# One-layer hybrid encoder step: where the MLP weights are cast, and when the position bias is made

## What was changed

The sixteen MLP weight blocks are cast from fp32 to bf16 once, from memory to memory, by sixteen DMAs queued behind the projection weights; every ring load of every pass then reads `w_s`, and the first sixteen wait for their cast. The weights are no longer laid out by block in the input: the kernel slices the plain matrices, so a source row is 2 KB (1.5 KB for `win`) where it was 16 KB for a partition of an MLP block. The write-backs are gone. The first loads of `table`, `oh` and x go ahead of the projection weights, the norm gain `gmix` and the round trip of the bias ahead of the small constants, and the x rows of pass 1 behind `Hrev`. The bias matmuls become a step T of TensorE and VectorE that stands just ahead of the first scores instead of ahead of K.

```diff
@@ Plan: order of the steps
-        self.now = 60.0
+        self.now = 25.0
...
-        if kind in ("K", "q", "V", "kv"):
+        if kind == "T":
+            self.put("dve", end, "T")
+        elif kind in ("K", "q", "V", "kv"):
...
+                if p == 0:
+                    self.later(first - 0.1, 2.0, "T")
...
         for n in range(16 * self.NP):
-            at = 22.0 + n if n < 4 else self.slot_free[n - 4] + 0.2
-            self.put("pool", at, "W", n)
-            if 16 <= n < 24 or 40 <= n < 48:
-                self.put("pool", min(at + 12.0, self.slot_free[n]), "WB", n)
+            self.put("pool", 40.0 + n if n < 4 else self.slot_free[n - 4] + 0.2, "W", n)
@@ build: inputs
-    win_d = din("win", [6, 128, 8, 384])
-    wout_d = din("wout", [128, 8, D])
-    wup_d = din("wup", [8, 128, 8, 512])
-    wdn_d = din("wdn", [8, 128, 8, 512])
+    win_d = din("win", [D, 2304])
+    wout_d = din("wout", [D, D])
+    wup_d = din("wup", [D, D_FF])
+    wdn_d = din("wdn", [D_FF, D])
@@ TensorE
             def tables():
-                e.wait_ge(*on("table"))
-                e.wait_ge(*on("oh"))
-                out = take("gv", ("gvb",))
-                e.matmul(out[0:8, 0:GLEN + 1], lhsT=table[:], rhs=ohs, start=True, stop=True).then_inc(*did("gv"))
                 e.wait_ge(*on("hrev"))
...
             def K(p):
-                if p == 0:
-                    tables()
...
+            e.wait_ge(*on("table"))
+            e.wait_ge(*on("oh"))
+            line = take("gv", ("gvb",))
+            e.matmul(line[0:8, 0:GLEN + 1], lhsT=table[:], rhs=ohs, start=True, stop=True).then_inc(*did("gv"))
@@ ScalarE and VectorE: the wait for the small constants moves from the start into the first use
             def ct(p, j):
                 e.wait_ge(*on("cu", (p, j)))
+                e.wait_ge(*on("small"))
...
-            e.wait_ge(*on("small"))
...
@@ VectorE
-            e.wait_ge(*on("small"))
+            e.wait_ge(*on("gmix"))
...
             for step in plan.order["dve"]:
-                if first and not (step[0] == "A" and step[1] == 0):
-                    tables()
-                    first = False
                 go[step[0]](*step[1:])
@@ GpSimd
             def init():
-                e.dma_start(out=WIN[:, 0], in_=win_d[0]).then_inc(*did("win0", None, 16))
+                e.wait_ge(*on("oh"))
+                def win(i):
+                    return win_d[:, 384 * i:384 * i + 384].rearrange("(k p) c -> p k c", p=128)
+
+                e.dma_start(out=WIN[:, 0], in_=win(0)).then_inc(*did("win0", None, 16))
...
-                e.dma_start(out=WOUT[:], in_=wout_d).then_inc(*did("wout", None, 16))
+                for c in range(2):
+                    e.dma_start(out=WOUT[:, :, 512 * c:512 * c + 512], in_=wout_d[:, 512 * c:512 * c + 512].rearrange(
+                        "(k p) c -> p k c", p=128)).then_inc(*did("wout", None, 16))
+                for i in range(16):
+                    ph, r = i // 8, i % 8
+                    if r < 4:
+                        src = wup_d[:, (ph * 4 + r) * 512:(ph * 4 + r) * 512 + 512]
+                    else:
+                        half, part = (r - 4) // 2, r % 2
+                        f0 = ph * 2048 + part * 1024
+                        src = wdn_d[f0:f0 + 1024, half * 512:half * 512 + 512]
+                    e.dma_start(out=w_s[i], in_=src.rearrange("(k p) c -> p k c", p=128)).then_inc(*did("cs%d" % i, None, 16))
 
             def W(n):
                 i = n % 16
-                ph, r = i // 8, i % 8
-                src = wup_d[ph * 4 + r] if r < 4 else wdn_d[ph * 4 + r - 4]
...
-                    if m in kept:
-                        e.wait_ge(*on("wb%d" % (m % 4), m))
-                e.dma_start(out=ring[n % 4][:], in_=src if n < 32 or 40 <= n < 48 else w_s[i]).then_inc(
-                    *did("w%d" % (n % 4), n, 16))
-
-            kept = set(range(16, 24)) | set(range(40, 48))
-
-            def WB(n):
-                e.wait_ge(*on("w%d" % (n % 4), n))
-                e.dma_start(out=w_s[n % 16], in_=ring[n % 4][:]).then_inc(*did("wb%d" % (n % 4), n, 16))
+                if n < 16:
+                    e.wait_ge(*on("cs%d" % n))
+                e.dma_start(out=ring[n % 4][:], in_=w_s[i]).then_inc(*did("w%d" % (n % 4), n, 16))
@@ SyncE
             def init():
+                e.dma_start(out=table[:], in_=table_d).then_inc(*did("table", None, 16))
+                e.dma_start(out=ohs, in_=oh_d).then_inc(*did("oh", None, 16))
                 for s in (3, 0, 1, 2):
                     n = {a: c for a, _, c in plan.norm_subs(0)}[s]
                     e.dma_start(out=xh[0][s][0:n, :], in_=x_rows(0, s)).then_inc(*did("xi0%d" % s, 0, 16))
-                e.dma_start(out=table[:], in_=table_d).then_inc(*did("table", None, 16))
-                e.dma_start(out=ohs, in_=oh_d).then_inc(*did("oh", None, 16))
+                e.dma_start(out=gmix[:], in_=gmix_d.partition_broadcast(128)).then_inc(*did("gmix", None, 16))
+                e.wait_ge(*on("gvb"))
+                e.dma_start(out=gscr, in_=gvb).then_inc(*did("gscr", None, 16))
...
-                for s in range(4):
-                    e.dma_start(out=xh[1][s][:], in_=x_rows(1, s)).then_inc(*did("xi1%d" % s, 1, 16))
 
             def tables():
-                e.wait_ge(*on("gvb"))
-                e.dma_start(out=gscr, in_=gvb).then_inc(*did("gscr", None, 16))
                 e.wait_ge(*on("gscr"))
                 e.dma_start(out=Hrev, in_=bass.AP(gscr.tensor, 0, [[1, 128], [GLEN + 1, 8], [1, 256]])).then_inc(
                     *did("hrev", None, 16))
+                for s in range(4):
+                    e.dma_start(out=xh[1][s][:], in_=x_rows(1, s)).then_inc(*did("xi1%d" % s, 1, 16))
...
             init()
-            tables()
...
                 if first and not (step[0] == "A" and step[1] == 0):
+                    tables()
                     cache()
```

More of the change, by code:

```diff
@@ L718, in dn @@
                 ins.then_inc(*did("dn", (q, ph, half, s)))
-            go = dict(K=K, q=q, V=V, kv=kv, c=c, u=u, b=b, zc=zc, S=S, PV=PV, M=M, Z=Z, OC=OC, OA=OA, up=up, dn=dn)
+            e.wait_ge(*on("table"))
+            e.wait_ge(*on("oh"))
+            line = take("gv", ("gvb",))
+            e.matmul(line[0:8, 0:GLEN + 1], lhsT=table[:], rhs=ohs, start=True, stop=True).then_inc(*did("gv"))
+            go = dict(T=tables, K=K, q=q, V=V, kv=kv, c=c, u=u, b=b, zc=zc, S=S, PV=PV, M=M, Z=Z, OC=OC, OA=OA, up=up, dn=dn)
             for step in plan.order["pe"]:
@@ L1062, in dve_program @@
             e.tensor_copy(out=gvb, in_=bank[bank_of["gv"]][0:8, 0:GLEN + 1]).then_inc(*did("gvb"))
-            e.wait_ge(*on("small"))
-            go = dict(A=A, G=G_, J=J, cu=cu, c2=c2, mx=mx, nr=nr, ya=ya, hc=hc, ha=ha, sq=sq_, da=da)
-            first = True
+            e.wait_ge(*on("gmix"))
+            go = dict(A=A, G=G_, J=J, T=tables, cu=cu, c2=c2, mx=mx, nr=nr, ya=ya, hc=hc, ha=ha, sq=sq_, da=da)
             for step in plan.order["dve"]:
-                if first and not (step[0] == "A" and step[1] == 0):
-                    tables()
-                    first = False
                 go[step[0]](*step[1:])
@@ L1074, in init @@
             def init():
-                e.dma_start(out=WIN[:, 0], in_=win_d[0]).then_inc(*did("win0", None, 16))
+                e.wait_ge(*on("oh"))
+                def win(i):
+                    return win_d[:, 384 * i:384 * i + 384].rearrange("(k p) c -> p k c", p=128)
+                e.dma_start(out=WIN[:, 0], in_=win(0)).then_inc(*did("win0", None, 16))
                 e.dma_start(out=mir, in_=mir_d).then_inc(*did("mir", None, 16))
-                e.dma_start(out=WIN[:, 1], in_=win_d[1]).then_inc(*did("win1", None, 16))
+                e.dma_start(out=WIN[:, 1], in_=win(1)).then_inc(*did("win1", None, 16))
                 e.wait_ge(*on("zero"))
@@ L1083, in init @@
                 for i in range(2, 6):
-                    e.dma_start(out=WIN[:, i], in_=win_d[i]).then_inc(*did("win%d" % i, None, 16))
-                e.dma_start(out=WOUT[:], in_=wout_d).then_inc(*did("wout", None, 16))
+                    e.dma_start(out=WIN[:, i], in_=win(i)).then_inc(*did("win%d" % i, None, 16))
+                for c in range(2):
[10 more added lines that the diff above has]
+                    e.dma_start(out=w_s[i], in_=src.rearrange("(k p) c -> p k c", p=128)).then_inc(*did("cs%d" % i, None, 16))
             def W(n):
                 i = n % 16
-                ph, r = i // 8, i % 8
-                src = wup_d[ph * 4 + r] if r < 4 else wdn_d[ph * 4 + r - 4]
                 if n >= 4:
@@ L1129, in pool_program @@
             init()
-            go = dict(W=W, WB=WB, XS=XS, X=X, Y=Y)
+            go = dict(W=W, XS=XS, X=X, Y=Y)
             for step in plan.order["pool"]:
@@ L1143, in init @@
                     e.dma_start(out=xh[0][s][0:n, :], in_=x_rows(0, s)).then_inc(*did("xi0%d" % s, 0, 16))
```

(15 more changed lines are left out.)

## The computation

```python
def rms_norm(x, g):
    xf = x.astype(jnp.float32)
    y = xf * lax.rsqrt(jnp.mean(xf * xf, axis=-1, keepdims=True) + EPS)
    return (y * g.astype(jnp.float32)).astype(x.dtype)

# in-projection of the normed rows, split into conv streams b, c, u and attention q, k, v
b, c, u, q, k, v = jnp.split(rms_norm(h, norm_mix) @ w_in, SPLITS, axis=-1)
y_conv = b * causal_conv(c * u, conv_w)                 # width 3, 512 channels
s = einsum(q, k) * HEAD_DIM ** -0.5 + rel_bias(table)   # 8 q heads, 2 kv heads, 64 wide; keys: 3 chunks of 64 and 16 meta rows
m = maximum(max(s), sink); p = exp(s - m)
y_attn = (p / (sum(p) + exp(sink - m))) @ v
h = h + jnp.concatenate([rms_norm(y_conv, g_conv), rms_norm(y_attn, g_attn)]) @ w_out
hid = jax.nn.relu(rms_norm(h, norm_mlp) @ w_up)         # 1024 -> 4096
h = h + (hid * hid) @ w_down                            # 4096 -> 1024
y = rms_norm(h, norm_final)
```

## The kernel as it stood

| | |
|---|---|
| median of 3 runs | 3194.66 us |
| profiled execution | 3195.05 us, span of its slowest core 3193.2 us |
| spans of the 8 cores | 3140.4 to 3193.2 us |
| granted TensorE clock, by core | 0.968 to 0.977 |
| TensorE matmul busy | 2792.3 us (87%) |
| VectorE, ScalarE busy | 1796.0 us (56%), 1146.7 us (36%) |
| chain that ended last | PE 55%, DVE 16%, DMA 9%, issue 7%, ACT 7% |
| queue q0 (loads, stores, casts) | 43.2% of 16 DMA engines |
| queue q1 (transposes and SyncE's loads) | 17.6% |
| HBM read, written | 407.65 MB, 50.83 MB |

### Profiler output for the unedited kernel

One profiled execution on the slowest core, in us unless ns is written; L12 is line 12 of the kernel. 1 busy time (PEld: TensorE's weight loads), 2 busy tenths in 40 slices (PEclk: granted clock), 3 DMA queues, 4 the chain that ended last, 5 costly groups with the idle time before them and its releaser, 6 DMA issues.

```text
span 3193.2 us, 51394 instructions; the slowest of 8 cores (3140.4 to 3193.2 us)
## 1 busy us (share of the span) xinstructions
PE 2792.3 (87%) x15314; PEld 1274.0 (40%) x15314; DVE 1796.0 (56%) x3090; ACT 1146.7 (36%) x2987; POOL 254.8 (8%) x485
## 2 busy tenths in 40 slices
PE   0468685887799999999999999999999999999997
PEld 0234332333334444444434344444444344444544
DVE  0556363464375656657474756656575757565543
ACT  0333241242243434343443434343434434343322
POOL 1000010000100001000101000000001000000001
PEclk9879897998899999999999999999999999999999
DMA  9318999669945555556555455556555455554545
GB/s 179 69 29 134 128 216 104 136 153 152 210 115 162 156 139 167 145 160 161 180 132 188 124 136 164 151 161 160 168 157 186 128 162 150 154 162 134 168 146 224
DMA packets 361863, 482.80 MB, mean 151 GB/s; under 512 B 297848, under 2 KB 299488, under 8 KB 324608
## 3 DMA queue, kind: packets, MB, share of 16 engines
q0 software_dynamic: 69104, 403.67, 43.2%
q1 hardware_dynamic: 292496, 75.84, 17.6%
HBM read 407.65 MB, written 50.83 MB: 144 GB/s over the span
## 4 chain that ended last, share of the span: by engine, by line
PE 55%; DVE 16%; DMA 9%; issue 7%; ACT 7%; SPq 2%; another core or an unknown queue 2%; DVEq 1%; ACTq 0%; POOL 0%; POOLq 0%
PE p_bank L702 21%; PE p_bank L716 18%; PE p_bank L527 8%; DMA s_PT<-s_PP 5%; ACT p_SS L841 3%; DVE p_SS L990 3%; DVE s_stat L993 3%; DMA s_h1nT<-s_xb 3%; PE p_bank L680 3%; PE p_bank L689 2%; DVE s_tmp L975 2%; DVE s_PP L1010 2%; ACT s_xb L733 1%; DVE s_hidT L1047 1%
## 5 line engine op out<-in xcount | busy, mean ns | idle before, releaser
L702 PE MATMUL p_bank<-s_h1nT,s_ring 128*128 128x512 bf16 (+2 forms) x4352 | 951.1, 371 | 16.0 <-DVE s_xh L1028 9.5
L716 PE MATMUL p_bank<-s_ring,s_hidT 128*128 128x512 bf16 (+1 forms) x4160 | 934.6, 383 | 19.9 <-DVE s_xh L1057 16.6
L716 PEld LDWEIGHTS p_bank<-s_ring,s_hidT 128*128 128x128 bf16 (+1 forms) x4160 | 402.5, 99 | 500.4 <-issue 41.5
L702 PEld LDWEIGHTS p_bank<-s_h1nT,s_ring 128*128 128x128 bf16 x4352 | 407.2, 98 | 449.2 <-issue 28.6
L527 PE MATMUL p_bank<-s_xsT,s_WIN 128*128 128x512 bf16 (+2 forms) x2312 | 505.0, 373 | 14.5 <-DVE s_xh L1057 10.3
L1047 DVE TENSOR_TENSOR s_hidT<-s_rt 128x512 bf16<-128x512 f32 (+2 forms) x544 | 353.3, 660 | 257.4 <-ACT s_rt L875 255.7
L841 ACT ACTIVATE p_SS<-p_SS,s_stat 128x273 f32<-128x273 f32 (+1 forms) x520 | 238.6, 459 | 687.8 <-DVE s_stat L993 687.7
L875 ACT ACTIVATE s_rt<-p_bank 128x512 f32<-128x512 f32 (+2 forms) x544 | 305.3, 576 | 474.0 <-PE p_bank L702 418.9
L527 PEld LDWEIGHTS p_bank<-s_xsT,s_WIN 128*128 128x128 bf16 x2312 | 218.6, 99 | 255.4 <-issue 27.9
L733 ACT ACTIVATE s_xb<-s_xh 128x1024 bf16<-128x1024 f32 (+2 forms) x138 | 145.7, 1056 | 363.3 <-DVE s_xh L1057 197.0
L1057 DVE TENSOR_TENSOR s_xh<-p_bank,s_xh 128x512 f32<-128x512 f32 (+1 forms) x260 | 177.1, 684 | 163.3 <-PE p_bank L716 163.3
(11 more groups left out here) (114 smaller groups left out, 1753.5 us busy)
## 6 DMA issues: line engine op xcount, KB each, us to landing
s_ring<-w_s POOLq DMA_DIRECT2D x232, 1024.0 KB, 6.5
yp<-s_xh POOLq DMA_DIRECT2D x64, 512.0 KB, 5.0
s_stage<-xp POOLq DMA_DIRECT2D x58, 512.0 KB, 6.4
s_xh<-xp POOLq DMA_DIRECT2D x58, 512.0 KB, 7.7
s_ring<-wup POOLq DMA_DIRECT2D x20, 1024.0 KB, 14.2
s_ring<-wdn POOLq DMA_DIRECT2D x20, 1024.0 KB, 10.3
w_s<-s_ring POOLq DMA_DIRECT2D x16, 1024.0 KB, 14.0
s_WIN<-win POOLq DMA_DIRECT2D x6, 768.0 KB, 21.6
```

What stands on the lines that cost most here:

```text
L702: ins = e.matmul(out[:, 0:T], lhsT=ring[n % 4][:, k, (f % 4) * 128:(f % 4) * 128 + 128], rhs=h1nT[:, k, 0:T], start=(k == 0), stop=(k == 7))
L716: ins = e.matmul(out[0:m, :], lhsT=hidT[:, f, s * 128:s * 128 + m], rhs=ring[(n + f // 8) % 4][:, f % 8, :], start=(f == 0), stop=(f == 15))
```

## On the chip

The kernel now needs 2.5% less time.

The changed kernel takes 3107.28 us (median); against the kernel before on the same chips the ratio is 0.9748, with a 95% interval of 0.9728 to 0.9769. It is faster by 2.5%. Medians are of all runs of a kernel; in some executions of every kernel the cores of one die were granted a lower clock and took longer, and the ratios leave those out. The slowest core's span fell from 3193.2 to 3101.9 us, and the cores moved together: 3140.4 to 3193.2 us before, 3089.8 to 3101.9 us after.

A forecast was written before the change was run, and what follows sets the result against it. It took TensorE's pace to bound the last 1960 us, with the loss earlier, in the start and under a DMA share of 0.88 to 880 us. Sum: 3194.7 - 95 - 40 + 25 = 3085 us, range 3020 to 3160.

The forecast's parts named there:

- the dense passes: From 253 to 880 us: removing most fp32 ring loads and 16 write-backs returns 95 us, at most 119 us.
- the start: Before 105 us: x, norm gain and bias detour first, K may begin near 60 us; 40 us of gain taken.
- The give-back: First pass beside the casts: its transposes under a full DMA give back about 25 us of the head start.
- a doubled price: Casts behind the projection weights: if short rows and the extra memory write double the price, they end near 255 us.
- The way to the other side: Casts at a third of the rate or less hold later loads until about 380 us: about 3210 us; slower 0.04.

## Afterwards

### Why the prediction came out in range, and which of its steps failed

The prediction said: 3194.7 us, less 95 us in the dense passes up to 880 us, less 40 us at the start, plus 25 us given back because pass 0 runs beside the casts; 3085 us, with 3020 to 3160 us as the range. 3107.28 us was measured. The term given back was too small by 40 us, and the reason given for the start left out what makes it possible. With the sizes that the runs show, the three terms give 3194.7 - 87.5 - 38.8 + 65.5 = 3134 us, 49 us above the forecast; that the time came within 22 us of it is luck, since the slowest core moved closer to the others, which no term held.

In what follows K is the first matmul block of pass 0, the first up-projection is where its MLP starts, and the rest is what a core does from there to its end; all three are medians over the cores of one execution.

**The main cause of the measured gain is the length of the weights' rows.** The change cuts them from 16 KB (12 KB for the in-projection) to 2 KB (1.5 KB), and only so can the DMA transposes of x and of the probabilities, which sit in another queue of the same 16 engines, get through beside the weights. Three pairs of kernels show it:

- Start order of the change, MLP weights loaded as before, no casts: 3199.37 us with long rows (ratio to before 1.0054, 1.0019 to 1.0089), and a ratio of 0.9798 (0.9699 to 0.9896) with short rows. This pair is the nearest to what the change did.
- The whole change with the long rows put back: 3213.02 us (1.0113, 1.0084 to 1.0142), slower than before, for 3107.28 us with short rows.
- The change with the blocks of the MLP weights the same in memory and only the walk of the casts changed: 3120.62 us in pieces of 2 KB, 3193.96 us in one straight run. Nothing else differs here, so this pair isolates the piece. While the long casts ran, a transpose of probabilities took 96.0 us at the median from issue to landing; beside short pieces 17.2 us.

```profile
s_PT<-s_PP SPq DMA_TRANSPOSE x4, 96.0
```

Short rows by themselves, with the start order and the loads of before, were not run; with casts and short rows but the old start order the kernel took 3143.83 us (0.9879), so the order is needed for part of the gain.

The packets tell the mechanism: while both queues have work, the engines take a packet of one and a packet of the other. With all rows long, 720 packets of the casts' queue and 720 of the transposes' went from 60 to 200 us, the large ones about 32.8 KB and 4.7 us each; in the changed kernel it was 6099 and 6097 in the 60 us from 120 to 180 us. A transpose is made of many small packets, and each waits for one of the bulk's. The Trainium skill, "DMA: Bandwidth & Descriptors", section "Queues, rings and completion order", says that each engine goes round its queue rows "at *packet* granularity". The equal counts agree with it. In the kernel before, the packets were smaller than those of the long casts: 1155 with 8.62 MB in the weights' queue from 26 to 93 us, about 7.5 KB each, beside 1186 in the other. So the 106 and 73 us of the last two pairs are the price of long casts, which the kernel before didn't have.

**The start, 40 us: the size was right, the reason was half of it.** The prediction credited the order: x, the norm gain and the bias detour first, K no longer behind the bias. In the kernel before, the 6 KB write of that detour stood beside the long rows, and the transposes of x stood behind it in SyncE's order; SyncE waited 66.2 us for it:

```profile
SPq L1158 <- DMA gscr<-s_hidT: 66.2, 1, 66.2
```

The order alone, with long rows, only moved the wait to the transposes: 3199.37 us, K at 94.4 us after 106.2, the first up-projection at 244.6 us after 244.5. Order and short rows without casts brought K to 45.5 us and the first up-projection to 205.7 us, 38.8 us sooner. The order with the casts in short rows was worth 34.1 us (first up-projection at 305.3 us without it, 271.2 us with it). The order does not work by itself, and the prediction named the row length only as a danger.

**The give-back, 25 us: this term was mis-sized.** It measured 65.5 us: the first up-projection starts at 205.7 us without the casts and at 271.2 us with them. One part is the end of the casts: near 155 us was forecast at 167 GB/s, with 255 us as the case of a doubled price, and the last cast landed between 250 and 260 us on the eight cores. The forecast blamed short rows and the extra write for such a price; with all rows long the casts moved 112 GB/s (15.73 MB in 140 us), so short rows are not the main part of it. The other part is what the casts do to pass 0. Pass 0 is a chain of transposes, each behind the one before through its buffers, and a transpose of probabilities took 18.6 us at the median of the first 253 us where it took 2.4 before. So the start as a whole lost 26.7 us where 15 us of gain were forecast.

**The dense passes, 95 us: measured 87.5 us** at the median core, from the first up-projection to the end (2911.2 to 2823.7 us). All five kernels that cast once ahead have 2818 to 2825 us here, whatever their rows and start order, so this part belongs to the casts' having been moved. Few bytes are saved: HBM reads went from 407.65 to 399.26 MB and writes stayed at 50.83 MB. The fp32 traffic went from passes in which TensorE has no time to lose into one in which it waits anyway. Without the casts short rows help here too. On the four cores with an even clock this part took 2890.6 us with short rows and the new start order, 2936.0 us with long rows and the same order, and 2906.8 us before. The waits for transposed probabilities were 22.2, 46.9 and 70.0 us, each on one core. These are single executions.

**The 31 us that no term held.** In the profiled executions a median core gained 60.8 us, the slowest 91.3 us: before, the slowest core stood 37.5 us above the median, afterwards 6.6 us. Part of that is chance. In twelve other executions of the kernel before with an even clock, the slowest core stood 22.5 us above the median on average, and in four executions of the changed kernel 9.9 us. Fifteen executions of the two kernels that load fp32 blocks in long rows in the dense passes have cores 25 to 60 us apart, 21 of the kernels with casts 12 to 41 us; the one with short rows and no casts had 17 and 41 us in two. It fits that a late transpose at the wrong moment costs one core more than another; that was not tested by itself.

**What the casts add.** Against short rows and the start order without them, they cost 65.5 us ahead of the first up-projection and give back 67 to 73 us behind it (2890.6 or 2896.3 to 2823.7 us). The ratios, 0.9748 (0.9728 to 0.9769) with and 0.9798 (0.9699 to 0.9896) without, don't tell the two apart. As far as they go, the part of the change that looks like its substance is about even; the layout that came with it, together with the start order, made the gain.

The way to the other side that was named, casts at a third of the rate that hold all loads until 380 us, did not come; its own terms (130 us later, 95 us back) add up to 3230 us and not to the 3210 us given. Long rows made a slower kernel by another way: quicker casts in the kernel with all rows long (over near 210 us), and a first up-projection at 378.0 us, because of the transposes.

### What to carry to other kernels

Before a bulk transfer is put beside small latency-bound ones (transposes, small loads), look at the length of its pieces, not only at its bytes: here long casts ended some 30 to 40 us sooner, and the kernels took 73 and 106 us longer. A load order that puts the urgent first helps only if the urgent can get through afterwards too. A DMA whose blocks lie one behind the other on both sides can go in larger packets than its rows suggest (32.8 KB here for a partition's 8 KB), so count the packets in the profile. When traffic is moved into a stretch that is idle, price every transfer that stretch depends on at its loaded latency (18.6 us here, not 2.4), times the number in the chain.

### What the runs showed of the hardware

A memory-to-memory cast from fp32 to bf16 moves about 100 to 115 GB/s (counted in bf16) at a DMA share of 1, where the first 105 us of the kernel before, mostly fp32 loads into the chip's own memory, moved 167 and bf16 ring loads 325 in their quickest 5 us. With long pieces it was 108 GB/s from 105 to 150 us with hardly anything beside it; with 2 KB pieces 99 and 110 GB/s in two stretches of 5 us in which transposes ran too. While both queues have work, as many packets of one go as of the other (720 and 720 from 60 to 200 us with all rows long, 6099 and 6097 from 120 to 180 us in the changed kernel, summed over the 16 engines), whatever their size.

TensorE's clock followed its own idleness. In the kernel with straight-walked blocks it was granted 0.55 from 80 to 210 us, with 9.28 us busy of 130; that is near the lower of its two levels, 1.2 GHz for 2.4. In the changed kernel it was 0.64 from 105 to 253 us, with 51.49 us busy of 148 and waits of up to 22.5 us, and 1.00 from 1040 to 3000 us, with 1885.48 us busy of 1960. The rows also show 1.00 in stretches ahead of the first K, such as 105 to 150 us with all rows long, where TensorE did nothing; the traces hold no record of the clock that early, so these say nothing of it. The slow clock adds to what late transposes cost: in the changed kernel the same two score matmuls took 0.40 us at 70.3 us, right after an idle stretch, and 0.29 us at 77.0 us. So the price of a stall is more than its length. The Trainium skill, "TensorE: Matmul & The Clock Gate", section "Part 1: The HAM clock gate (the "warmup" mystery)", describes a gate set by how busy the array has been of late; these rows agree.
